# The GLU and a gate inside the recurrence of a decoder layer, group norm in the convolution's loop, tap matrices loaded ready-made

**Profile.** How to read it: one execution, slowest core, us unless ns; L and a number is a source line. 1 busy time by engine, 2 the same in 40 slices (tenths; PEclk the granted TensorE clock), 3 DMA queues, 4 the chain that set the end, 5 groups by cost and what they waited for, 6 DMA issues and landing times.

```text
span 2271.9 us, 54276 instructions; the slowest of 8 cores (2261.9 to 2271.9 us)
## 1 busy us (share of the span) xinstructions
PE 1739.0 (77%) x21400; PEld 953.6 (42%) x21400; DVE 1070.7 (47%) x1549; ACT 1000.4 (44%) x2090; POOL 470.4 (21%) x547
## 2 busy tenths in 40 slices
PE   2856655988899756598699757598699767598698
PEld 1336542543443246343344346343344346343343
DVE  2685516145422865515332865515342766525331
ACT  3855424333425746423334746423343746423331
POOL 1441231004100521102200521101300431101300
PEclk9879856999899979699899979699899869699899
DMA  6331042867685330093797430084697430084685
GB/s 136 67 54 24 4 95 68 158 153 130 131 146 113 72 58 4 1 176 91 144 171 137 92 58 4 2 163 98 132 175 140 84 58 4 25 150 99 118 139 121
DMA packets 85094, 215.42 MB, mean 95 GB/s; under 512 B 39472, under 2 KB 53936, under 8 KB 69455
## 3 DMA queue, kind: packets, MB, share of 16 engines
q0 software_dynamic: 29232, 154.61, 39.7%
q1 hardware_dynamic: 55615, 57.35, 8.9%
HBM read 341.87 MB, written 15.27 MB: 157 GB/s over the span
## 4 chain that ended last, share of the span: by engine, by line
PE 56%; DVE 14%; issue 12%; ACT 11%; DMA 4%; POOL 1%; DVEq 0%; SPq 0%; ACTq 0%; POOLq 0%
PE psall L423 15%; PE psall L778 10%; PE psall L802 10%; PE psall L736 4%; PE psall L522 2%; PE psall L502 2%; PE psall L473 2%; DMA wball<-w_wide 2%; PE psall L761 1%; DVE SH L1431 1%; DMA xu<-x_p 1%; PE psall L486 1%; ACT SH L846 1%; DVE SH L1228 1%; DVE SH L1217 1%
## 5 line engine op out<-in xcount | busy, mean ns | idle before, releaser
L423 PE MATMUL psall<-hT,wball 128*128 128x512 bf16 (+2 forms) x2320 | 454.4, 358 | 7.9 <-ACT SH L912 6.2
L423 PEld LDWEIGHTS psall<-hT,wball 128*128 128x128 bf16 x2320 | 204.6, 102 | 250.1 <-issue 51.2
L778 PE MATMUL psall<-SH 128*128 128x512 bf16 (+1 forms) x1280 | 238.0, 348 | 5.4 <-ACT SH L1100 5.4
L802 PE MATMUL psall<-SH 128*128 128x512 bf16 (+1 forms) x1088 | 237.5, 379 | 0.0
L1267 DVE TENSOR_TENSOR SH<-psall,SH 128x512 bf16<-128x512 f32 x161 | 106.8, 688 | 158.6 <-ACT SH L929 141.3
L778 PEld LDWEIGHTS psall<-SH 128*128 128x128 bf16 x1280 | 109.2, 99 | 129.8 <-issue 15.6
L802 PEld LDWEIGHTS psall<-SH 128*128 128x128 bf16 (+1 forms) x1088 | 106.0, 99 | 130.1 <-issue 5.9
L1439 DVE TENSOR_TENSOR SH<-psall,SH 128x512 bf16<-128x512 f32 (+1 forms) x160 | 91.7, 595 | 130.5 <-ACT SH L1113 130.5
L1113 ACT ACTIVATE SH<-psall 128x512 f32<-128x512 f32 (+1 forms) x160 | 80.1, 521 | 139.3 <-PE psall L778 136.5
L423 PE MATMUL psall<-SH,wball 128*128 128x512 bf16 (+1 forms) x640 | 124.4, 358 | 22.2 <-ACT SH L1082 20.4
L502 PE MATMUL psall<-SH 64*64 64x64 bf16 x4128 | 108.2, 204 | 38.2 <-issue 32.6
(11 more groups left out here) (217 smaller groups left out, 3181.3 us busy)
## 6 DMA issues: line engine op xcount, KB each, us to landing
SH<-w_wide POOLq DMA_DIRECT2D x64, 1024.0 KB, 11.5
wball<-w_wide POOLq DMA_DIRECT2D x56, 1024.0 KB, 9.9
wball<-w_narrow POOLq DMA_DIRECT2D x52, 512.0 KB, 11.0
xu<-x_p SPq DMA_DIRECT2D x24, 512.0 KB, 7.6
SH<-xu SPq DMA_DIRECT2D x64, 135.5 KB, 3.4
gain<-gains SPq DMA_DIRECT2D x16, 512.0 KB, 5.9
y_p<-SH SPq DMA_DIRECT2D x16, 512.0 KB, 2.8
xu<-swkv SPq DMA_DIRECT2D x8, 512.0 KB, 5.9
```

The lines of the kernel that those rows point to most:

```text
L423: m = P.matmul(psb[bs[si]][:, 0:c1 - c0], lhsT=w[:, k, oc * 128:(oc + 1) * 128], rhs=rhs[:, k, c0:c1], start=(k == 0), stop=(k == nk - 1))
L778: m = P.matmul(psb[k][:, 0:c1 - c0], lhsT=w[:, kc, oc * 128:(oc + 1) * 128], rhs=h2T[:, kc, c0:c1], start=(kc == 0), stop=(kc == KC - 1))
L802: m = P.matmul(psb[ks[b]][0:r, :], lhsT=aT[:, fg * 8 + f, b * 128:b * 128 + r], rhs=w[:, f, :], start=(fg == 0 and f == 0), stop=(fg == 3 ...
```

**Timings so far.**

- time, median of 3 runs: 2290.31 us (2284.32 to 2425.8)
- profiled execution: 2272.98 us, span of its slowest core 2271.9 us
- busy in the span: TensorE 77%, VectorE 47%, ScalarE 44%, GpSimd 21%
- chain that ended last: TensorE 56%, VectorE 14%, issue 12%, ScalarE 11%, DMA 4%
- DMA: 215.42 MB, mean 95 GB/s

**Computes.**

```python
proj = h @ w_in                       # all columns at once
# A: conformer branch
u = u_val * sigmoid(u_gate)           # GLU
c = depthwise_conv(concat([conv_buf, u]), conv_w, width=31) + conv_b
o_a = silu(layer_norm(c, ln_g, ln_b)) @ w_conv_out
# B: RWKV-7 branch, per token and head
sk = einsum('vk,k->v', s, kk_t)
s  = s * w_t - sk * (kk_t * a_t) + v_t * k_t
y_t = einsum('vk,k->v', s, r_t)
yc = y - mean(y);  y_n = yc * rsqrt(mean(yc * yc) + GN_EPS) * lnx_g + lnx_b   # per head
o_b = ((y_n + bonus) * g) @ w_rwkv_out
m = (sigmoid(gate_a) * o_a + sigmoid(gate_b) * o_b) @ w_out
x = x + rms_norm(m);  x = x + rms_norm(relu(rms_norm(x) @ w_ff_up)**2 @ w_ff_down)
```

**Change tried.** The products of the GLU and of gate B are cut into units of one output block, 8 matmuls in passes 1 to 3. In passes 1 to 3 all 24 units stand between the steps of the recurrence; in pass 0 the 8 of gate B stand there and the 16 of the GLU between the steps of the sample stage. Their sigmoids and multiplications follow one step later on ScalarE and VectorE. Group norm is worked a block at a time inside the convolution's loop in passes 1 to 3, and in front of it in pass 0. Gate A moves behind the first output projection. The tap matrices are laid out by numpy as eight 128x2048 arrays in DRAM, and GpSimd's queue loads them into three buffers. The bfloat16 copy of the convolution's output is made by ScalarE from PSUM, no longer by VectorE. The order of weight tiles in the ring and several buffers move with it.

```diff
+def _lay_taps(cwf):
+
+    d = np.zeros((8, 128, 32, 64), np.float32)
+    w = cwf.reshape(128, 8, 32).transpose(1, 0, 2)
+    for p in range(128):
+        d[:, p, :, p % 64] = w[:, p]
+    return d.reshape(8, 128, 2048)
...
+def _glu_units(i):
+
+    return [("glu", i + x, oc) for oc in range(4) for x in range(2)]
+
+
+def dense_units(p):
+
+    gate = [[("gateb", i, oc) for oc in range(4)] for i in range(2)]
+    return gate[0] + gate[1] if p == 0 else _glu_units(0) + gate[0] + _glu_units(2) + gate[1]
+
+
+SAMPLE_UNITS = _glu_units(0) + _glu_units(2)
...
+        k, due = 0, []
+        for step in chunk_order(p):
+            if step[0] == "dense":
+                for _ in range(step[1]):
+                    yield "D", k, 0
+                    due.append([k, 1])
+                    k += 1
+                continue
+            yield step
+            for e in due:
+                e[1] -= 1
+            while due and due[0][1] <= 0:
+                yield "E", due.pop(0)[0], 0
+        for e, _ in due:
+            yield "E", e, 0
...
             if r: yield "RX", t - 2, 0
+            if p > 0: yield "dense", 1, 0
             if a: yield "I", t, 1
             if b: yield "I", t - 1, 4
             if t + 1 < n: yield "S", t + 1, 0
             if 0 <= t - 1 < n: yield "T", t - 1, 0
+            if (1 <= t <= 8) if p == 0 else not 2 <= t <= 7: yield "dense", 1, 0
             if r: yield "RU", t - 2, 0
             if a and t < 8: yield "I", t, 2
             if b: yield "I", t - 1, 5
+            if p > 0: yield "dense", 1, 0
             if r: yield "RY", t - 2, 0
...
+        def dense(p, unit, pool=ALL):
+            stage, i, oc = unit
+            if stage == "glu" and i % 2 == 1:
+                tile(stage, p, i, [oc], hT, segs(p), lambda oc, si: [("dve.u", p, (i // 2) * 4 + oc, si, 1)], pool=pool)
+            else:
+                tile(stage, p, i, [oc], hT, segs(p), lambda oc, si: [("act.gate", stage, p, i, oc, si)], pool=pool)
+
...
+                if kc < KC:
+                    dense(0, SAMPLE_UNITS[kc], six)
...
+                dense(0, SAMPLE_UNITS[8 + kc], six)
...
             for kc in range(KC + 2):
+                if p > 0 and kc <= KC:
+                    groupnorm(p, kc, others)
                 if kc < KC:
-                    q.wait_ge(*on("dve.D", p, kc))
+                    q.wait_ge(*on(f"dma.taps{kc % 3}", p, kc))
                     q.wait_ge(*on(f"dma.u4{kc // 2 % 2}", p, kc // 2))
-                    k = bank(others, ("conv", p, kc, 0), ("act.cT", p, kc, 0))
+                    k = bank(others, ("conv", p, kc, 0), ("act.cbf", p, kc, 0))
...
                 samples()
-            groupnorm(p)
-            gates("gateb", p, 0)
-            gates("gateb", p, 1)
-            glu(p)
-            gates("gatea", p, 0)
-            tails(p)
-            gates("gatea", p, 1)
+                for kc in range(KC + 1):
+                    groupnorm(p, kc, ALL)
+                tails(p)
             conv(p)
+            if p > 0:
+                tails(p)
             q.wait_ge(*on("dve.zb", p, KC - 1, len(segs(p)) - 1))
             outproj(p, "ro", zb)
+            gates("gatea", p, 0)
+            gates("gatea", p, 1)
             q.wait_ge(*on("act.csl", p, KC - 1))
             outproj(p, "co", csl)
...
+        def squash(p, unit):
+            stage, i, oc = unit
+            if stage == "glu" and i % 2 == 1:
+                return
+            kc = (i // 2) * 4 + oc if stage == "glu" else i * 4 + oc
+            for si, (c0, c1) in enumerate(segs(p)):
+                if stage == "glu":
+                    if kc >= 2:
+                        q.wait_ge(*on("dve.u", p, kc - 2, si, 1))
+                    elif p == LASTP:
+                        q.wait_ge(*on("dma.shift", 1))
+                dst = sgt[p][kc % 2][si] if stage == "glu" else GB[:, kc, c0:c1]
+                q.wait_ge(*on("pe.mm", stage, p, i, oc, si))
+                A.activation(out=dst, in_=psb[BANK[(stage, p, i, oc, si)]][:, 0:c1 - c0], func=AF.Sigmoid).then_inc(*done("act.gate", stage, p, i, oc, si))
+
...
+        def conv(p, kc):
             n = ncol(p)
-            q.wait_ge(*on("dve.u", p, KC - 1, len(segs(p)) - 1, 1))
-            for kc in range(KC):
-                q.wait_ge(*on("pe.conv", p, kc))
-                for si, (c0, c1) in enumerate(segs(p)):
-                    A.activation(out=cT[:, kc, c0:c1], in_=psb[BANK[("conv", p, kc, si)]][:, 0:c1 - c0], func=AF.Identity, bias=pc("conv_b", kc), scale=1.0).then_inc(*done("act.cT", p, kc, si))
-                q.wait_ge(*on("act.cT", p, kc, len(segs(p)) - 1))
-                if kc >= 3:
-                    q.wait_ge(*on("pe.ln", "msq", p, kc - 3))
-                A.activation(out=csq[kc % 3][:, 0:n], in_=cT[:, kc, 0:n], func=AF.Square).then_inc(*done("act.csq", p, kc))
+            q.wait_ge(*on("pe.conv", p, kc))
+            for si, (c0, c1) in enumerate(segs(p)):
+                A.activation(out=cT[:, kc, c0:c1], in_=psb[BANK[("conv", p, kc, si)]][:, 0:c1 - c0], func=AF.Identity, bias=pc("conv_b", kc), scale=1.0).then_inc(*done("act.cT", p, kc, si))
+            if kc >= 3:
+                q.wait_ge(*on("pe.ln", "mean", p, kc - 3))
+            for si, (c0, c1) in enumerate(segs(p)):
+                A.activation(out=cbf[kc % 3][:, c0:c1], in_=psb[BANK[("conv", p, kc, si)]][:, 0:c1 - c0], func=AF.Identity, bias=pc("conv_b", kc), scale=1.0).then_inc(*done("act.cbf", p, kc, si))
+            C.same("act.cbf", "all", p, kc)
+            q.wait_ge(*on("act.cT", p, kc, len(segs(p)) - 1))
+            if kc >= 3:
+                q.wait_ge(*on("pe.ln", "msq", p, kc - 3))
+            A.activation(out=csq[kc % 3][:, 0:n], in_=cT[:, kc, 0:n], func=AF.Square).then_inc(*done("act.csq", p, kc))
+
+        def normconv(p):
+            for kc in range(KC + 1):
+                if kc < KC:
+                    square(p, kc)
+                if kc > 0:
+                    deviation(p, kc - 1)
+                    if p > 0:
+                        conv(p, kc - 1)
+            if p == 0:
+                tails(p)
+                for kc in range(KC):
+                    conv(p, kc)
+            else:
+                tails(p)
 
...
+        def gated(p, unit):
+            stage, i, oc = unit
+            if stage != "glu" or i % 2 == 0:
+                return
+            kc = (i // 2) * 4 + oc
+            for si in range(len(segs(p))):
+                pv, g = psb[BANK[("glu", p, i, oc, si)]], sgt[p][kc % 2][si]
+                q.wait_ge(*on("pe.mm", "glu", p, i, oc, si))
+                q.wait_ge(*on("act.gate", "glu", p, i - 1, oc, si))
+                if si == 0:
+                    V.tensor_tensor(out=uext[:, kc, 30:542], in0=pv[:, 0:512], in1=g, op=ALU.mult).then_inc(*done("dve.u", p, kc, si, 0))
+                    if p == LASTP:
+                        V.tensor_tensor(out=u32[:, kc, 0:30], in0=pv[:, 482:512], in1=g[:, 482:512], op=ALU.mult).then_inc(*done("dve.u", p, kc, si, 1))
+                    else:
+                        C.same("dve.u", p, kc, si, 1)
+                else:
+                    V.tensor_tensor(out=uexq[:, kc, :, 30:34], in0=s4(pv[:, 0:64]), in1=s4(g), op=ALU.mult).then_inc(*done("dve.u", p, kc, si, 0))
+                    V.tensor_tensor(out=u32[:, kc, 0:64], in0=pv[:, 0:64], in1=g, op=ALU.mult).then_inc(*done("dve.u", p, kc, si, 1))
+
...
+                if kc >= 5:
+                    stage, i = (WIDE_FIRST if p == 0 else WIDE_LATER)[kc - 5]
+                    load(stage, p, i)
...
+            behind = {4: [("glu", 1)]} if p == 0 else {8: [("glu", 2), ("glu", 3)], 12: [("gateb", 1)], 20: [("ro", 0), ("ro", 1)]}
             for step, ci, lev in wkv_order(p):
+                if step == "D":
+                    for stage, i in behind.get(ci, ()):
+                        load(stage, p, i)
...
+        def taps(p, kc):
+            if kc >= 3:
+                q.wait_ge(*on("pe.conv", p, kc - 3))
+            G.dma_start(out=Dt[kc % 3], in_=taps_d[kc].rearrange("p (g c) -> p g c", g=32)).then_inc(*done(f"dma.taps{kc % 3}", p, kc, by=16))
...
+            load("gatea", p, 0)
...
+            q.wait_ge(*on("pe.tok", "KB", p, 7))
+            for kc in range(3):
+                taps(p, kc)
             for kc in range(KC):
                 q.wait_ge(*on("act.y", p, 7))
                 if p == 0:
@@ -1595,37 +1697,27 @@
                 if kc >= 2:
                     q.wait_ge(*on("pe.gmean", p, kc - 2, len(segs(p)) - 1))
                 G.tensor_copy(out=ybf[kc % 2][:, 0:ncol(p)], in_=ych[:, kc, 0:ncol(p)]).then_inc(*done("pool.ybf", p, kc))
+                if p > 0 and 2 <= kc < 7:
+                    taps(p, kc + 1)
...
+            if p == 0:
+                for kc in range(3, KC):
+                    taps(p, kc)
...
+                if kc == 3:
+                    load("gatea", p, 1)
+            load("co", p, 0)
```

More of the change, by code:

```diff
@@ L60 @@
 PC_MU = 80
-PC_CW = 106
-PC_N = 106 + 256
+PC_N = 106
 def _fm(v):
```

(96 more changed lines are left out.)

190 lines of the change are left out of this document (59 added, 131 removed).

**After the run.** The kernel now needs 1.4% less time.

The changed kernel takes 2251.76 us (median of 4 runs, 2248.79 to 2263.22), the kernel before 2287.32 us (2282.22 to 2425.8). The ratio is 0.9861, with a 95% interval of 0.9813 to 0.9909: 1.4% less, some 32 us, where 150 were forecast.

The account below looks back on a forecast made before the run. It took the kernel, where changed, as a row of stages that each leave engines idle: 79 us for 117 saves 38 a pass, 114 over passes 1 to 3, plus 36 in pass 0, 150 off 2290; 2140 us, 2065 to 2205.

Parts of the forecast that it names:

- 150 were forecast: Whole kernel: 114 us saved in passes 1 to 3 and 36 in pass 0, 150 off 2290.
- the forecast's 18: Recurrence, per pass: 24 insertions of 1.8 us only partly fit some 35 us of idle gaps, so 18 us are added.
- The entry of the convolution's loop: Before the convolution's loop: 9 us, since the first tap matrix lands about 11 us after issue, behind a gate tile.
- The loop: Convolution merged with group norm: eight rounds of convolution, statistics and three group-norm matmuls, 4.9 us each, 39 in all.
- Pass 0: Group norm stays apart; the sample stage, TensorE half idle at clock 0.59, takes the GLU; 36 us given.
- Gate A, set behind the first output projection: After the first output projection: 14.5 us of products less 4 for the layer-norm wait they cover.
- a wait for the layer norm: 4.3 us idle in the window that holds it, to be covered by gate A.
- loop with its exit: Convolution's loop to the output projection: eight rounds, 39 us, and 2 of exit.
- the forecast's 117: Pass 1 before the change, from group norm at 927.3 us to the output projection at 1044.6: 117 us.
- The forecast's own case for no gain: Products fill no gap (43 us a pass), tap loads pace the loop at 11 us a block; within 2% 0.05, slower 0.03.
- Its price of 2310 us: Whole kernel in the case for no gain: a pass gains nothing and the kernel takes about 2310 us.

**Why the prediction was wrong in its size.**

**The main cause.** The change moves 43.4 us of dense products a pass into a recurrence with 35 us of idle TensorE time. The forecast let the recurrence grow by 18 us, as if the products could fill some 25 of the 35. This is the step that failed: the recurrence grew by 33 us in pass 1 (115.6 to 148.8, median of the cores), by 35 in pass 2 and by 41 in pass 3, so the move itself saves 10, 9 and 3 us. On one core, in pass 1, the products took 49.4 us of busy time there. Of this the stage's own matmuls gave back 9.7 (79.8 to 70.1 us, at a granted clock of 0.94 instead of 0.86) and the idle time 7.6 (35.0 to 27.4 us); the rest, 32.1, is the growth.

The runs separate two causes. With seven of eight matmuls of each inserted unit left out, the stage of pass 1 took 130.1 us; with the units whole and the evictions left out (the sigmoids and multiplications that read their results), 140.9; with both left out, 123.8. Over the three passes the seven eighths of the products cost 17 us in the mean, and the evictions 7. The 17 is what is left after the clock: with these matmuls gone it fell to 0.81 on that core, and the stage's own matmuls took 11.4 us longer. The evictions cost, by the trace, since scores and inverse products wait for the banks that they hold, 14.6 us on that core; the run that leaves them out also takes their work off ScalarE and VectorE, and so doesn't show the banks alone. That the forecast's 18 is near 17 is chance: it counted neither the clock nor the evictions. Another 8 to 16 us stay with the last eighth of the products and whatever else 24 breaks cost.

TensorE's matmuls come in the program's order: on six cores of the changed kernel the trace has all 21400, in the same order but for at most 34 places. The Trainium skill says the same, in "PSUM — Partial Sum Buffer", section "Engine vs sequencer instructions": matmuls start and complete in program order. A unit that stands ahead of a step thus delays this step whether the step would have waited or not. With the evictions out, 21.2 us of idle time were left (140.7 less 119.48), among them waits for VectorE at the scores and at the scaled state (5.6 and 4.6 us). Whether other places for the units would fill these was not tried.

**The entry of the convolution's loop** was put at 9 us and took 14.7 in pass 1. GpSimd issues the first three tap matrices only behind its last state update (945.95 us on one core) and behind a gate tile (946.95), at 947.53. TensorE there waits 10.48 us for the first and goes on at 960.95, 13.4 us after the issue, where the forecast took 11; the DMA engines were 99% busy from 949.9 to 960.9. With the tap loads left out the entry took 4.8 us. In the last pass it took 27.6: the queue that feeds the convolution first waits for the end of the recurrence in order to store its state, and TensorE then waits 20.8 us for the shifted copies. With the store moved behind these transfers the entry took 14.3. The forecast had not looked at what else stood in that queue.

**The loop** was put at 4.9 us a block, the work of TensorE alone. The starts of two convolutions in a row lay 5.6 us apart (967.71 and 973.31 on one core), and the whole stretch from the first to the last took 43.8 us (median, pass 1). On that core 2.4 us of this are the first convolution, which runs at the low clock after the wait for its tap matrix (6.07 us instead of 3.65), and 5.0 are waits at the variance product. The tap loads are not the reason for these waits (the loop took 42.8 us without them), nor is ScalarE's second read of the bank (45.2 with the copy made by VectorE). The traces show a ring of two engines instead:

```profile
975.84 0.63 ACT L1065 ACTIVATE SH<-SH 128x512 bf16<-128x512 f32 x1 [2.67 <-DVE SH L1401]
977.04 0.63 ACT L1075 ACTIVATE SH<-SH 128x512 f32<-128x512 f32 x1
977.77 0.69 DVE L1405 TENSOR_TENSOR SH<-SH 128x512 f32<-128x512 f32 x1 [2.03 <-ACT SH L1075]
980.57 0.69 DVE L1401 TENSOR_TENSOR SH<-SH,psall 128x512 f32<-128x512 f32 x1 [0.17 <-DVE SH L1411]
981.36 0.63 ACT L1065 ACTIVATE SH<-SH 128x512 bf16<-128x512 f32 x1 [2.01 <-DVE SH L1401]
```

ScalarE's square of a block (L1065) waits for VectorE's subtraction (L1401). In VectorE's order this stands behind three operations on the block before, whose first (L1405) waits for ScalarE's deviation (L1075), and the deviation stands behind the square. One turn here takes 5.5 us; from the third block on the turns take 5.36 to 5.92 us on all eight cores. The convolution's evictions stand behind the deviation, and TensorE's next variance product waits for the bank that they free. With one operation more in VectorE's part of the ring, the copy, the turns took 5.76 to 6.36 us on all cores. No run turned the order round, so the ring is read from the traces.

**Pass 0** was given 36 us, without a sum, because its sample stage has TensorE half idle; it gained 8 by the start of the next recurrence. The reason given held. From the recurrence's last state product to the first product of group norm, before and after:

```profile
274.30:350.60 76.30, 38.80 (x899) 29.39 (x897) 21.73 (x19) 20.04 (x31) 26.82 (x19) 0.55 0.41 91
```

```profile
282.20:368.40 86.20, 62.86 (x1153) 38.75 (x1152) 28.23 (x43) 24.66 (x46) 31.50 (x32) 0.86 0.69 134
```

Here 37.7 us of the GLU's products cost 8 us (77.5 to 85.6, median of the cores): the stage's own matmuls fell from 38.8 to 25.1 us as the clock rose from 0.55 to 0.86. The gain went elsewhere. The recurrence grew by 9 us with gate B's eight units (118.7 to 127.2). On one core group norm, which is not merged with anything, went from 29.5 to 42.1 us from the first mean product to the last gate product, with 17.9 us of waits at the gate product for VectorE, 4.4 before; and the sample part of the convolution waited 17.4 us for its shifted copies, 1.3 before. These causes are read from the traces, not tried.

**What was right, and what cost less.** The stage between recurrence and convolution shrank by 72 us in passes 1 and 2. Gate A, set behind the first output projection, was to cost 10.5 us and cost less: from the first output projection to w_out the time went from 36.0 to 42.7 us in pass 1 (median of the cores), 7 us more, and 7 and 6 in the other passes. It covers a wait for the layer norm of 5.72 us, which the forecast read as 4.3, and the second projection behind it took 13.98 us instead of 16.49. One core before, and gate A after:

```profile
1058.72 16.49 PE L423 MATMUL psall<-SH,wball 128*128 128x512 bf16 x64 [5.72 <-ACT SH L1082]
```

```profile
1026.15 13.98 PE L472 MATMUL psall<-hT,wball 128*128 128x512 bf16 x64
```

The misses add up: 15, 17 and 23 us in the recurrences, 6, 6 and 19 at the entries, 9 in each loop with its exit (49.8 us from the first convolution to the first output projection, for 41), 28 in pass 0: about 140. Against them stand 11 us that gate A cost less over three passes, and about 13 by which the blocks taken out, counted from the recurrence's last matmul, were longer than the forecast's 117 (120.6, 121.1 and 122.8). That leaves about 115, where 118 were missing.

The forecast's own case for no gain, that the products fill no gap and the tap loads pace the loop at 11 us a block, was half right: the products saved little, but a turn of the loop took 5.4 to 5.9 us. Its price of 2310 us does not follow from its terms: a loop of 88, 9 at the entry, 2 of exit, 10.5 for gate A and 43 for the products are 152 us for 117, or about 2360 us.

**What to carry to other kernels.**

Idle time of an engine that works in order is not by itself room for other work. In the recurrence 43 us of products cost 33 to 41, in the sample stage 38 us cost 8. Ask at which instruction each pause ends, and count what the inserted work holds after it has run, above all the banks until another engine has read them. When a stage is pulled forward, look at what its transfers now stand behind in their queue, for a wait that was free at the old place can be the new limit. A loop made of two stages can be paced by a chain through several engines, as here, and then takes longer than the sum of one engine's instructions.

**What the runs showed of the hardware.**

The products sped up the work around them. On core 3 the recurrence's own matmuls took 79.8 us of busy time before at a granted clock of 0.86, and 70.1 (119.48 less 49.4 for the products) at 0.94 with the units in; with the units cut to an eighth the clock was 0.81 and they took 81.5 (92.65 less 11.1). The medians of the eight cores are 79.7, 70.3 and 81.2 us. The mean clock lies between the two levels, 1.2 and 2.4 GHz, as the stretches at either level are mixed. A run that leaves the products out of this stage therefore understates what they cost.

Before the change, TensorE paused in the recurrence at even distances, in the chain's words for nothing that the profile shows:

```profile
882.13 1.32 issue
...
886.32 1.36 issue
...
890.39 1.50 issue
...
894.51 1.38 issue
```

Waits put down to "issue" made up 20.3 us of the idle time of this stage on core 3, and 6.4 with the products in it. Between the pauses shown here (core 0) the timeline holds 123 to 125 matmuls, each with its weight load. The Trainium skill, "Runtime: NRT & Kernel Launch", section "Instruction fetch mechanics", says that instructions are fetched in blocks of 256 and that crossing a block is mostly hidden. The distance agrees, 128 matmuls with their loads. If the pauses are these crossings, they are not hidden here, with 1.3 to 1.5 us each; no run tried it apart, so the cause stays open.

The cores lie further apart after the change: 2224.9 to 2262.2 us in the profiled execution, 2261.9 to 2271.9 before. The four executions after the change spread by 20 to 37 us, six of the kernel before, beside the experiments, by 11 to 27.

```profile
core 2: 2224.9 us, clock 0.903
...
core 4: 2262.2 us, clock 0.895
```

The slowest core sets the metric, so of the 30 us that the middle core gained (2266.7 to 2236.9, the median of die 0) the slowest showed 10 in this execution. The slowest core's recurrence of pass 1 took 157.3 us at a clock of 0.90, against 147.9 at 0.94 on core 2.
